# Gate and up projections of a SwiGLU feed-forward block by seven block products instead of eight

## What was changed

In parts 1 to 9, gate and up of one tile (three token chunks by two weight tiles, each over 8 contraction tiles) are cut into blocks of half the contraction: `b11`, `b21` are the two halves of the gate tile, `b12`, `b22` those of the up tile, and `a` has a row for each chunk. For two of the three chunks the eight block products become seven (a Strassen-like scheme with sums of weight blocks and sums of token blocks); the third chunk keeps its four. A pair takes 11 block products of 12 matmuls instead of 12. The sums of token blocks (`s1`, `n2`, `s3`, `s4`) are formed once in each layer, in part 0, and lie where xT and half of one chunk's operands lay, which are saved to DRAM and loaded again for part 10. The sums of weight blocks (`t1`, `n2`, `t3`, `t4`) are made by VectorE for every pair. Some partial sums are copied from PSUM by ScalarE and added again by VectorE. Weights are split in halves of a tile (20 in each part for 6 whole tiles), in a ring of six half slots.

```diff
+        FORMS = {"a11": lambda k: (hi[:, k, C0], lo[:, k, C0]), "a12": lambda k: (hi[:, k + HALF, C0], lo[:, k + HALF, C0]),
+                 "a22": lambda k: (hi[:, k + HALF, C1], lo[:, k + HALF, C1]),
+                 "a31": lambda k: (hi[:, k, C2], lo[:, k, C2]), "a32": lambda k: (hi[:, k + HALF, C2], lo[:, k + HALF, C2]),
+                 "s1": lambda k: (xT_r[:, k, C0], xT_r[:, k, C2]), "n2": lambda k: (xT_r[:, k + HALF, C2], xT_r[:, k + HALF, C1]),
+                 "s3": lambda k: (hi[:, k, C1], xT_r[:, k, C1]), "s4": lambda k: (lo[:, k, C1], xT_r[:, k + HALF, C0])}
+        SUM_FORMS = ("s1", "n2", "s3", "s4")
+        OP_OF = {n: i for i, n in enumerate(["b11", "b21", "n2", "t1", "t3", "b12", "t4", "b22"])}
+        SLOT_OF = [0, 1, 2, 3, 4, 5, 0, 1, 2, 3, 4, 5, 0, 1, 2, 3, 4, 5, 2, 3]
...
+            def load_rest(j):
+                row = j * 256 + 256
+                sp.wait_ge(sums_made, j * 2 * SUMS + SUMS)
+                sp.wait_ge(op_lo, j * OPS + 2)
+                load(row, 2)
+                sp.wait_ge(op_lo, j * OPS + 8)
+                load(row, 3)
+                sp.wait_ge(sums_made, j * 2 * SUMS + 2 * SUMS)
+                sp.wait_ge(op_lo, j * OPS + 10)
+                load(row, 4)
+                sp.wait_ge(op_lo, j * OPS + 16)
+                load(row, 5)
+
+            def load_first(j, row):
+                sp.wait_ge(op_lo, j * OPS + 19)
+                load(row, 0)
+                sp.wait_ge(op_lo, j * OPS + 20)
+                load(row, 1)
+
...
+            def paired(j, after):
+                raw = j * 16 + (ROUNDS + 2) * 16
+                act.wait_ge(down_mm, j * DOWN + DOWN + 1)
+                sums_ready(j, 0)
+                act.wait_ge(raw_in[1], raw)
+                for n in range(2, 6):
+                    op_high(j, n)
+                pair_copy(j, 0, 1, 0, gate[:, 0, :])
+                op_after(j, 6, 0, 2)
+                pair_silus(j, 0, 0, 2)
+                op_after(j, 7, 0, 4)
+                pair_silus(j, 0, 1, 0)
+                act.wait_ge(pair_h_lo, j * UNITS + NCH)
+                pair_copy(j, 0, 5, 1, h[:, 0, :])
+                pair_copy(j, 0, 7, 2, h[:, 1, :])
+                act.wait_ge(raw_in[2], raw)
+                op_after(j, 8, 0, 5)
+                op_after(j, 9, 0, 6)
+                sums_ready(j, 1)
+                op_after(j, 10, 0, 7)
+                op_after(j, 11, 0, 8)
+                pair_silus(j, 0, 2, 1)
+                op_after(j, 12, 0, 9)
+                pair_split_h(j, 0)
+                act.wait_ge(raw_in[3], raw)
+                op_after(j, 13, 0, 11)
+                pair_copy(j, 1, 1, 0, gate[:, 0, :])
+                op_after(j, 14, 1, 2)
+                pair_silus(j, 1, 0, 2)
+                op_after(j, 15, 1, 4)
+                pair_silus(j, 1, 1, 0)
+                act.wait_ge(pair_h_lo, j * UNITS + 2 * NCH)
+                pair_copy(j, 1, 5, 1, h[:, 0, :])
+                pair_copy(j, 1, 7, 2, h[:, 1, :])
+                act.wait_ge(raw_in[4], raw)
+                op_after(j, 16, 1, 5)
+                act.wait_ge(raw_in[5], raw)
+                op_after(j, 17, 1, 6)
+                pair_silus(j, 1, 2, 1)
+                op_after(j, 18, 1, 9)
+                pair_split_h(j, 1)
+                op_after(j, 19, 1, 11)
+                after(j + 1)
+
...
+            def forms():
+                for ch in range(NCH):
+                    dve.wait_ge(x_kept[ch], 16)
+                for k in range(HALF):
+                    dve.wait_ge(form_scaled, k + 1)
+                    form(xT[:, k, C2], xT[:, k + HALF, C1], k + HALF, xT[:, k, C1], ALU.add)
+                dve.wait_ge(form_made, HALF)
+                for k in range(HALF):
+                    form(xT[:, k, C1], xT[:, k, C0], k, xT[:, k, C1], ALU.subtract)
+                for k in range(HALF):
+                    form(xT[:, k + HALF, C1], xT[:, k, C0], k, xT[:, k, C2], ALU.subtract)
+                for k in range(HALF):
+                    dve.wait_ge(form_made, 2 * HALF + k + 1)
+                    form(xT[:, k + HALF, C0], xT[:, k + HALF, C0], k + HALF, xT[:, k + HALF, C1], ALU.add)
...
+            def block_sum(j, t, out, in0, in1, op, after=0):
+                if after:
+                    dve.wait_ge(sums_made, j * 2 * SUMS + (t * SUMS + after))
+                dve.tensor_tensor(out, in0, in1, op).then_inc(sums_made, 1)
+
+            def first_sums(j, t):
+                raw = j * 16 + (ROUNDS + 2) * 16
+                dve.wait_ge(raw_in[2 * t], raw)
+                dve.wait_ge(raw_in[2 * t + 1], raw)
+                block_sum(j, t, spare["t1"], blocks["b12"], blocks["b11"], ALU.subtract)
+                block_sum(j, t, spare["t3"], blocks["b22"], blocks["b12"], ALU.subtract)
+
+            def second_sum(j, t):
+                block_sum(j, t, spare["n2"], spare["t1"], blocks["b22"], ALU.subtract, 1)
+
+            def third_sum(j, t):
+                block_sum(j, t, spare["t4"], blocks["b21"], spare["n2"], ALU.add, 3)
+
...
+            def op_low(j, n):
+                dve.wait_ge(op_hi, j * OPS + (n + 1))
+                dve.tensor_tensor(op_slot(n)[1], op_source(n), op_slot(n)[0].bitcast(F32), ALU.subtract).then_inc(op_lo, 1)
+
...
+            def next_ops(j, k):
+                if k == 2:
+                    first_sums(j, 0)
+                if k == 3:
+                    second_sum(j, 0)
+                if k == 4:
+                    third_sum(j, 0)
+                    op_low(j, 0)
+                if k == 5:
+                    op_low(j, 1)
+
+            def first_part():
+                scale(0, 0, True)
+                split(0, 3)
+                mult_and_split(0, 0)
+                split(0, 4)
+                forms()
+                scale(0, 1, False)
+                split(0, 5)
+                for name in SUM_FORMS[0:2]:
+                    for k in range(HALF):
+                        form_low(name, k)
+                mult_and_split(0, 1)
                 for k in range(KT):
-                    if k == 2:
-                        split(i + 1, 0)
-                    for ch in range(NCH):
-                        d = i * DOWN + (k * NCH + ch)
-                        dve.wait_ge(down_mm, d + 2)
-                        if k == 0 and ch == 0:
-                            dve.wait_ge(down_added, d + 2)
-                        of = ps[:, DOWN_BANK[k * NCH + ch], 0:CW]
-                        if first:
-                            dve.tensor_copy(mix[:, k, chunk(ch)], of).then_inc(down_added, 1)
-                        else:
-                            dve.tensor_tensor(mix[:, k, chunk(ch)], of, mix[:, k, chunk(ch)], ALU.add
-                                              ).then_inc(down_added, 1)
-                split(i + 1, 1)
-                split(i + 1, 2)
+                    down_adds_of(0, k, True)
+                    form_low(SUM_FORMS[2 + k // HALF], k % HALF)
+                    next_ops(0, k)
...
+            def paired(j, during):
+                for n in range(2, 7):
+                    op_low(j, n)
+                gate_first(j, 0)
+                gate_third(j, 0)
+                gate_first_scaled(j, 0)
+                op_low(j, 7)
+                up_second(j, 0)
+                first_sums(j, 1)
+                op_low(j, 8)
+                second_sum(j, 1)
+                op_low(j, 9)
+                third_sum(j, 1)
+                gate_second(j, 0)
+                op_low(j, 10)
+                op_low(j, 11)
+                up_first(j, 0)
+                h_of(j, 0, 0, 1)
+                h_of(j, 0, 1, 0)
+                h_low(j, 0, 0, 1)
+                op_low(j, 12)
+                h_of(j, 0, 2, 2)
+                h_low(j, 0, 1, 0)
+                h_low(j, 0, 2, 2)
+                op_low(j, 13)
+                op_low(j, 14)
+                gate_first(j, 1)
+                gate_third(j, 1)
+                gate_first_scaled(j, 1)
+                op_low(j, 15)
+                up_second(j, 1)
+                op_low(j, 16)
+                op_low(j, 17)
+                gate_second(j, 1)
+                op_low(j, 18)
+                up_first(j, 1)
+                h_of(j, 1, 0, 1)
+                h_of(j, 1, 1, 0)
+                h_low(j, 1, 0, 1)
+                h_of(j, 1, 2, 2)
+                h_low(j, 1, 1, 0)
+                h_low(j, 1, 2, 2)
+                op_low(j, 19)
+                for k in range(KT):
+                    down_adds_of(j + 1, k)
+                    during(j + 1, k)
...
+            def product(slot, name, bank, first):
+                for k in range(HALF):
+                    x_hi, x_lo = FORMS[name](k)
+                    out, w = ps[:, bank, 0:CW], [part[:, k, :] for part in op_slot(slot)]
+                    pe.matmul(out, w[0], x_hi, start=first and k == 0, stop=False, skip_group_check=True)
+                    pe.matmul(out, w[0], x_lo, start=False, stop=False, skip_group_check=True)
```

(219 more changed lines are left out.)

144 lines of the change are left out of this document (107 added, 37 removed).

## The program it belongs to

```python
def swiglu(h, w_gate, w_up, w_down):
    return (jax.nn.silu(h @ w_gate) * (h @ w_up)) @ w_down

...
        x = x + rms_norm(mix.astype(x.dtype), P['g_mix_post'][layer])
        hn = rms_norm(x, P['g_ffn_pre'][layer])
        ff = swiglu(hn, P['w_ffn_gate'][layer], P['w_ffn_up'][layer], P['w_ffn_down'][layer])
        x = x + rms_norm(ff.astype(x.dtype), P['g_ffn_post'][layer])
```

## Baseline

| | us |
|---|---|
| time, median of 3 runs | 3647.88 (3642.58 to 3650.96) |
| span of the profiled execution | 3648.2 |
| its TensorE busy | 3408.0 (93%) |
| its VectorE busy | 1797.6 (49%) |
| its ScalarE busy | 1215.0 (33%) |

### Its profile

The page is one execution under the profiler, slowest core; times in us unless marked ns, Lnnn a source line. Parts: engine busy times, 40 slices in busy tenths (PEclk is TensorE's granted clock), DMA queues, the critical chain, the costliest instruction groups (busy, mean ns, idle before and its releaser), DMA issues. The chain is left out here.

```text
span 3648.2 us, 53435 instructions
## 1 busy us (share of the span) xinstructions
PE 3408.0 (93%) x20194; PEld 3125.7 (86%) x20194; DVE 1797.6 (49%) x3242; ACT 1215.0 (33%) x2254; POOL 458.6 (13%) x919
## 2 busy tenths in 40 slices
PE   7999788989898899999999989988889999999998
PEld 7999676666666699999999988987669999999997
DVE  6444316565656665344334456324667434333435
ACT  5343234445454663111211144112456211211123
POOL 0000213223233041000000021000205000000002
PEclk8999889889898999999999999998989999999999
DMA  5232553122111151111111112223533111111111
GB/s 143 98 104 98 159 165 86 56 61 79 33 39 32 49 159 47 46 40 40 52 40 40 40 30 67 97 68 127 175 104 105 52 40 40 46 46 40 40 52 50
DMA packets 343170, 263.30 MB, mean 72 GB/s; under 512 B 70790, under 2 KB 305674, under 8 KB 343013
## 3 DMA queue, kind: packets, MB, share of 16 engines
q1 hardware_dynamic: 331192, 218.34, 20.2%
q0 software_dynamic: 11824, 42.93, 3.3%
HBM read 202.60 MB, written 58.62 MB: 72 GB/s over the span
## 5 line engine op out<-in xcount | busy, mean ns | idle before, releaser
L462 PE MATMUL ffn_ps<-parts_hi,ffn_w_hi 128*128 128x368 f32 x2496 | 829.8, 332 | 14.3 <-DVE ffn_w_lo L1032 14.3
L463 PE MATMUL ffn_ps<-parts_lo,ffn_w_hi 128*128 128x368 f32 x2496 | 827.2, 331 | 0.0
L464 PE MATMUL ffn_ps<-parts_hi,ffn_w_lo 128*128 128x368 f32 x2496 | 824.7, 330 | 0.0
L462 PEld LDWEIGHTS ffn_ps<-parts_hi,ffn_w_hi 128*128 128x128 f32 x2496 | 471.2, 189 | 17.5 <-DVE ffn_w_lo L1032 15.7
L463 PEld LDWEIGHTS ffn_ps<-parts_lo,ffn_w_hi 128*128 128x128 f32 x2496 | 470.5, 188 | 1.8 <-issue 0.3
L464 PEld LDWEIGHTS ffn_ps<-parts_hi,ffn_w_lo 128*128 128x128 f32 x2496 | 471.0, 189 | 0.0
L462 PE MATMUL ffn_ps<-ffn_h_hi,ffn_w_hi 128*128 128x368 f32 x1056 | 351.0, 332 | 3.0 <-DVE mix L1120 3.0
L464 PE MATMUL ffn_ps<-ffn_h_hi,ffn_w_lo 128*128 128x368 f32 x1056 | 349.1, 331 | 0.0
L463 PE MATMUL ffn_ps<-ffn_h_lo,ffn_w_hi 128*128 128x368 f32 x1056 | 348.1, 330 | 0.0
L1199 DVE TENSOR_TENSOR mix<-ffn_ps,mix 128x368 f32<-128x368 f32 x432 | 229.4, 541 | 166.7 <-PE ffn_ps L464 166.7
L823 POOL TENSOR_TENSOR ffn_gate<-ffn_gate,ffn_w_raw 128x368 f32<-128x368 f32 x36 | 37.6, 1046 | 1529.7 <-ACT ffn_w_raw L938 1526.7
(11 more groups left out here) (507 smaller groups left out, 6365.5 us busy)
## 6 DMA issues: line engine op xcount, KB each, us to landing
out_w_first<-in_w_ffn_gate_dram SPq DMA_DIRECT2D x44, 512.0 KB, 3.8
ffn_w_raw<-in_w_ffn_up_dram SPq DMA_DIRECT2D x44, 512.0 KB, 3.8
first_w_raw<-in_w_in_ab_dram SPq DMA_DIRECT2D x27, 512.0 KB, 3.9
out_w_first<-in_w_ffn_down_dram SPq DMA_DIRECT2D x22, 512.0 KB, 4.4
ffn_w_raw<-in_w_ffn_down_dram SPq DMA_DIRECT2D x22, 512.0 KB, 3.2
rwkv_prep<-xT POOLq DMA_DIRECT2D x4, 2208.0 KB, 7.4
qkv_proj<-qk_out_sb POOLq DMA_DIRECT2D x16, 552.0 KB, 3.0
atts_k_page<-in_cache_k_dram SPq DMA_DIRECT2D x32, 256.0 KB, 2.9
```

The lines of the kernel that those rows point to most:

```text
L462: pe.matmul(out, w_hi, x_hi, start=first, stop=False)
L463: pe.matmul(out, w_hi, x_lo, start=False, stop=False)
L464: return pe.matmul(out, w_lo, x_hi, start=False, stop=last)
```

## Expected

The prediction took TensorE to set the time in the loop of parts 1 to 9. Saving 71.5 us less about 24 of waits left 47 us, giving 3600 us, with a range of 3576 to 3635.

## On the chip

Change in run time: -1.6%.

| | before | after |
|---|---|---|
| median, us | 3645.53 (3642.58 to 3650.96) | 3590.57 (3579.38 to 3595.48) |
| ratio after to before | | 0.984, 95% interval 0.9821 to 0.9859 |
| span of the profiled execution, us | 3648.2 | 3589.6 |
| TensorE busy, us | 3408.0 | 3344.9 |
| VectorE busy, us | 1797.6 | 2052.5 |

The median before is over four executions, one more than in the table ahead of the prediction. The kernel is faster by 55 us, within the range that was forecast. The next two rows are of the kernel after: busy time in two stretches of the trace, each exactly one part of the loop (from the start of its gate and up to the start of the next part's). Columns: the stretch, its length, busy time and instruction count of TensorE, weight loads, VectorE, ScalarE, GpSimd, then granted clock, DMA share, GB/s.

A forecast was written before the change was run, and what follows sets the result against it.

The forecast's parts named there:

- the number of matmuls: Loop parts 1 to 9, both layers: 24 fewer matmuls a part at 0.166 us each, 71.5 us saved in all.
- VectorE and ScalarE would have room: Loop parts: VectorE's work would rise to 42 of 67.5 us a part and ScalarE's to about 20, both fitting.
- The way to a slower kernel that was named: Loop parts: TensorE waits 0.25 us before each of 22 products, losing 99 us; about 3690 us; chance of slower 0.06.
- a weight sum and a half split in VectorE's queue between two adds to `mix`: Down projection of loop parts: TensorE waits 0.3 to 0.6 us a part, 5 to 10 us in all.
- Part 0 would lose 16 us over both layers: Part 0's down projection: 16 token-block sums and 16 low parts ahead in VectorE's queue cost perhaps 8 us a layer.

## Looking back

### Why the prediction was right

The main cause is the number of matmuls, as was forecast: each of the 18 loop parts (9 in each layer) has 24 fewer of its 432, and TensorE sets the time there. Gate and up of a part took 48.15 us before and 44.1 to 44.2 after, which is 71.8 us over 18 parts, against 71.5 forecast from 24 matmuls of 0.166 us in each. (That pace was read a little low: a stretch of 143 us was taken for two parts, 864 matmuls, but holds 853; a part took 72.54 us, 0.168 us a matmul, which would have made the forecast 72.5.) With one block product added back in each pair, and everything else of the change in place, a part took 73.0 us where it had taken 72.5 before the change, and the kernel took 3659.5 us, slower than the kernel before by 0.27% (interval 0.12% to 0.43%). All of the gain of the loop, and more, hangs on those 24 matmuls.

- VectorE and ScalarE would have room: forecast 42 and 20 us of a part, measured 41.8 and 19.3 of 69.0. In gate and up itself TensorE hardly waits (44.10 us a part from first to last matmul in the first layer, 44.22 in the second, where the 263 steps between 264 matmuls at 0.168 us are 44.2), although partial sums go through a ScalarE copy and a VectorE add between products. The way to a slower kernel that was named, 0.25 us of waiting before each of 22 products, did not come about.
- In the down projection, a weight sum and a half split in VectorE's queue between two adds to `mix` were forecast to cost 5 to 10 us in all: measured 8.5 us, 0.53 us in 16 of 18 parts. It is one gap, 0.59 us from one matmul's start to the next, always before the 18th product, where two PSUM banks alternate and the add that frees the bank stands behind both operations. With one sum moved to where five banks rotate, the gap was gone, down was at its 24.06 us again, and VectorE's work was the same.
- Part 0 would lose 16 us over both layers, because 16 sums of token blocks and 16 low parts stand in VectorE's queue ahead of what its down projection needs: measured 10.9. The step was right in kind, too large, and in part made up of other things than it named. Two of its numbers were off. The 16 token sums were priced at 0.73 us, a mean of another group of that operation whose median is 0.59 and whose longest is 1.34 us; they took 8.41 us, 0.53 apiece, and hid in VectorE's free time. And of the 16 low parts only 8, 3.7 us, stood ahead of the multiplication and split of h that down waits for. With these 8 moved behind it, part 0's down fell from 29.5 to 25.4 us. Of these 4.1 us a layer about 1.5 were matmuls at half clock behind the wait, which the forecast did not have. The 1.4 us left above the 24.06 us of the kernel before lie around the 0.7 us wait for an add later in the same projection. So the term came out at two thirds of its size, with some 3 us of half clock in it.
- What the forecast missed altogether is 7.3 us of gain outside parts 1 to 9. The kernel before let ScalarE wait 4.3 us, at the end of the output projection, for semaphores that TensorE sets only when that projection is over; the change dropped the wait, because the slots it guards are guarded by another one. Behind it in ScalarE's order stood the squares that GpSimd adds up and TensorE then sums, so TensorE stood 2.56 us, with a stretch at half clock after it. The kernel before with only this wait taken out took 3635.91 us, 0.31% less (interval 0.14% to 0.47%), and in its trace the output projection with part 0's gate and up was 7.7 us shorter over both layers.

So the sum was forecast as 71.5 less 8 less 16, about 47, and was 71.8 less 8.5 less 10.9 plus 7.3, or 59.7 us in the two blocks. Both errors, a cost put too high and a gain not seen, lean to the same side, 12 us together. The medians differ by 55 us; the rest of the program takes some microseconds more or less from execution to execution (1821 to 1838 us in six profiled ones).

### What to carry to other kernels

Where TensorE is busy throughout, as in this loop, fewer matmuls are worth their pace (a window's length over its count, not the listed duration). VectorE at 60% load (41.8 of 69.0 us) cost time in this loop only where its queue put two operations in front of the one that frees a PSUM bank; count the banks that TensorE fills in turn there, and move the extra work to where there are more of them. Work that is done once, as the low parts in part 0, belongs behind what the next stage waits for in the same queue, even if the engine has time for all of it. Read a diff also for waits that it drops at its edges: a wait on a semaphore that its producer sets only at the end of a stage holds back everything behind it in that engine's order.

### What was not expected of the hardware

The half clock behind a short gap. In part 0's down projection of the kernel after, TensorE once went 2.07 us from one matmul to the next, waiting for the first low part of h, and shortly behind it 11 or so matmuls came 0.307 us apart where the others come 0.168 apart; the granted clock there was 0.50, the lower of its two levels, and 0.94 over the whole projection. In a kernel that differs from it by one weight sum, made earlier in VectorE's queue, the same gap of 2.08 us stood in the same place, and no matmul behind it ran at the half rate. Ten microseconds around the gap by the windows view, the kernel after (with the slow matmuls by themselves) and then the one with the earlier sum:

```profile
1415.00:1425.00 10.00, 8.13 (x37) 7.33 (x37) 8.20 (x18) 5.70 (x13) 0.00 (x0) 0.83 0.07 22
1419.70:1423.00 3.30, 3.30 (x13) 3.30 (x12) 2.44 (x5) 3.20 (x8) 0.00 (x0) 0.50 0.02 5
```

```profile
1424.00:1434.00 10.00, 8.12 (x46) 7.30 (x45) 8.79 (x19) 5.72 (x13) 0.00 (x0) 1.00 0.07 20
```

And the whole down projection of part 0 in the kernel with the earlier sum:

```profile
1422.26:1449.93 27.67, 25.47 (x145) 24.03 (x145) 23.78 (x49) 6.88 (x16) 0.00 (x0) 1.00 0.13 38
```

Granted clock 1.00, and 27.5 us where the kernel after took 29.5: of the 2.04 us, 0.5 are the smaller gap before the 18th product, so the half clock cost about 1.5, the nine matmuls by which 46 exceed 37. Each kernel behaved alike in both of its layers, and the one with a block product added back in each pair, whose part 0 is that of the kernel after, took 29.55 us in both of its layers. The moved sum acts only later in that down projection, so why the clock fell in one kernel and not in the other stays open.
